# Moving 12 of 31 depthwise convolution taps from TensorE to VectorE in a two-layer hybrid decoder trunk

## The chip, the cores and the metric

The kernel runs on the 8 cores of one Trainium2 chip. Each core takes one of the 8 sequences of the batch and runs the same program on it; the cores exchange nothing. The metric is the device time in microseconds (us) of the slowest core. Engine names as in the profile: PE is TensorE, PEld its weight loads, DVE is VectorE, ACT is ScalarE, POOL is GpSimd, SP is SyncE.

## The reference

Two layers, each with a mixer, a cross-attention into 256 memory tokens and an MLP, every one between two RMS norms. The change touches only the convolution group of the mixer:

```python
SEQ = 4096; D_MODEL = 1024; DEPTH = 2; CONV_CH = 512; CONV_WIDTH = 31

def causal_depthwise_conv(u, w, b):
    out = lax.conv_general_dilated(
        u, w[:, None, :], window_strides=(1,), padding=[(CONV_WIDTH - 1, 0)],
        dimension_numbers=("NWC", "WIO", "NWC"), feature_group_count=u.shape[-1])
    return out + b

def hybrid_mixer(h, w_in, b_forget, conv_w, conv_b, conv_ln_g, conv_ln_b, w_out):
    z = h @ w_in            # columns: a 512, g 512, q 512, k 512, v 512, f 8
    ...
    u = a * jax.nn.sigmoid(g)
    u = causal_depthwise_conv(u, conv_w, conv_b)
    u = jax.nn.silu(layer_norm(u, conv_ln_g, conv_ln_b))
    ...                     # forgetting attention on q, k, v, f
    return jnp.concatenate([u, att], axis=-1) @ w_out
```

Each of the 512 channels is convolved over time with its own 31 weights.

## The kernel before

Activations lie feature-major: channels on the 128 partitions, time along the free dimension. A layer has three stages with a barrier between them: the mixer's projections with the convolution (8 tiles of NT = 512 time steps), attention with the output projection and the cross-attention (8 tiles), and the MLP (16 tiles of 256). The change is in the first stage, the loop `for j in range(NTILES)` of `layer`.

A tile j of that stage is written in this order, and each engine takes its own part of it strictly in this order; semaphores stand between the engines:

1. Four times, for a channel group cc of 128 channels: 8 matmuls for a (L386), 8 for g (L391), a sigmoid on ACT (L395), and the product `u` on DVE (L397).
2. The layer norm of the tile before, `ln_part(j-1)`: square and cast of the convolution's result `acc` (L466, L467), 8 matmuls (L469, L472), and a chain through ACT, DVE and POOL (L474 to L485), whose result goes out to memory.
3. The projections q and k (L406, 64 matmuls, evacuated by ACT at L411), v (L417, 32) and f (L426, 8), and a chain of small DVE operations on f (L434 to L443).
4. `prenorm` of tile j+1: squares on ACT (L275), 8 matmuls (L277), two activations, and 8 DVE operations that write `hT` (L286), which the projections of tile j+1 read.
5. In tile 0 only, `build_dg`: 124 DVE operations (L366), each of which scales the identity by the weights of one tap of one channel group and so gives a diagonal 128x128 matrix.
6. The convolution of tile j: for each channel group, 31 matmuls with the diagonal matrices (L456) add up in one PSUM bank, over the window `u[:, cc, k:k + NT]` shifted by the tap k. ACT then adds the bias and writes `acc` (L459). `acc` is the buffer `yraw`.

All matmul groups but those of the norms take their PSUM bank from `nextB()`, which gives out the four banks `pB` in turn. A group's first matmul waits until the group four before it has been evacuated. The first group after the four of the convolution is that of a in tile j+1.

```python
    def nextB():
        i = bstate["i"] % 4
        bstate["i"] += 1
        return pB[i], ("pB", i)
```

Of the kernel before, what the change touches and what calls it, by code (L numbers as in the profile page):

```python
# [6 lines left out]
F32 = mybir.dt.float32  # L7
BF16 = mybir.dt.bfloat16
AF = mybir.ActivationFunctionType
ALU = mybir.AluOpType  # L10
# [3 lines left out]
NT = 512  # L14
# [150 lines left out]
def build(S, L, dbg=False):  # L165
# [3 lines left out]
    P = Prog()  # L169
# [26 lines left out]
    sb = SB(nc)  # L196
    vec = sb.alloc("vec", [128, L, NV], F32)
    cstf = sb.alloc("cstf", [128, 256], F32)
    identb = sb.alloc("identb", [128, 128], BF16)
# [23 lines left out]
# [4 lines that stand above are left out]
# [8 lines left out]
    def load_w(dst, src, K, C, wkey, step=1024, kstep=None, after=()):  # L235
# [7 lines left out]
        for c0 in range(0, C, step):  # L243
# [13 lines left out]
         reads=["vec"], writes=["negb"])  # L257
# [72 lines left out]
    def layer(l, xsrc):  # L330
# [7 lines left out]
        win = sb.alloc("win", [128, KC, IN_COLS], BF16)  # L338
        u = sb.alloc("u", [128, 4, NT + 30], BF16)
        halo = sb.alloc("halo", [128, 4, 30], BF16)  # L340
        dg = sb.alloc("dg", [128, 124, 128], BF16)
        acc = yraw
        sg1 = sb.alloc("sg", [128, NT], F32)
        sg = [sg1, sg1]
# [16 lines left out]
        CW = 69  # L361
        pending = []

        def build_dg():
            for idx in range(124):
                P.op("dve", lambda e, idx=idx: e.tensor_scalar(  # L366
                    out=dg[:, idx, :], in0=identb[:], scalar1=vec[:, l, CW + idx:CW + idx + 1], scalar2=None, op0=ALU.mult),
                    reads=["identb", "vec"], writes=[("dg", idx)])
        def xload(jj, src):
            dma("sp", xt[jj % 2][:], src.rearrange("(k p) t -> p k t", p=128)[:, :, jj * NT:(jj + 1) * NT], [],  # L370
                ckeys(("xt", jj % 2)), "xl%d" % (jj % 2))
        xload(0, xsrc)
        for j in range(NTILES):
# [9 lines left out]
            for cc in range(4):  # L383
                bank_a, ka = nextB()
                for k in range(KC):
                    P.op("pe", lambda e, k=k, cc=cc, bank=bank_a: e.matmul(  # L386
                        bank[:, :], lhsT=win[:, k, cc * 128:(cc + 1) * 128], rhs=hT[:, k, :],
                        start=(k == 0), stop=(k == KC - 1)), reads=[("win", 0), ("hT", k)], writes=[ka])
                bank_g, kg = nextB()
                for k in range(KC):  # L390
                    P.op("pe", lambda e, k=k, cc=cc, bank=bank_g: e.matmul(  # L391
                        bank[:, :], lhsT=win[:, k, 512 + cc * 128:512 + (cc + 1) * 128], rhs=hT[:, k, :],
                        start=(k == 0), stop=(k == KC - 1)), reads=[("win", 0), ("hT", k)], writes=[kg])
                sgt = sg[cc % 2]
                P.op("act", lambda e, bank=bank_g, sgt=sgt: e.activation(out=sgt[:], in_=bank[:, :], func=AF.Sigmoid),  # L395
                     reads=[kg], writes=["sg"])
                P.op("dve", lambda e, bank=bank_a, sgt=sgt, cc=cc: e.tensor_tensor(  # L397
                    out=u[:, cc, 30:30 + NT], in0=bank[:, :], in1=sgt[:], op=ALU.mult),
                    reads=[ka, "sg"], writes=[("u", cc)])
            if pending:  # L400
                pending.pop(0)()
            for which, col0, dst in (("q", 1024, Qm), ("k", 1536, Km)):
                for c in range(4):
                    bank, bk = nextB()
                    for k in range(KC):
                        P.op("pe", lambda e, k=k, c=c, bank=bank, col0=col0: e.matmul(  # L406
                            bank[:, :], lhsT=win[:, k, col0 + c * 128:col0 + (c + 1) * 128], rhs=hT[:, k, :],
                            start=(k == 0), stop=(k == KC - 1)), reads=[("win", 1), ("hT", k)], writes=[bk])
# [3 lines left out]
                         reads=[bk], writes=[("qk", c % 2)])  # L412
                    dma("sp", dst[c * 128:(c + 1) * 128, T0:T0 + NT], qs_[:], [("qk", c % 2)], [("scr", which)], "qkst%d" % (c % 2))
            for sbk in range(4):
                bank, bk = nextB()
                for k in range(KC):
                    P.op("pe", lambda e, k=k, sbk=sbk, bank=bank: e.matmul(  # L417
                        bank[:, :], lhsT=hT[:, k, sbk * 128:(sbk + 1) * 128], rhs=win[:, k, 2048:2560],
                        start=(k == 0), stop=(k == KC - 1)), reads=[("win", 2), ("hT", k)], writes=[bk])
                blk = 4 * j + sbk  # L420
                P.op("act", lambda e, bank=bank, blk=blk: e.activation(
                    out=Vaug[:, blk, :, 0:64], in_=bank[:, :].rearrange("p (h d) -> p h d", h=8), func=AF.Copy),
                    reads=[bk], writes=["Vaug"])
            bank, bk = nextB()
            for k in range(KC):
                P.op("pe", lambda e, k=k, bank=bank: e.matmul(  # L426
                    bank[0:8, :], lhsT=win[:, k, 2560:2568], rhs=hT[:, k, :],
                    start=(k == 0), stop=(k == KC - 1)), reads=[("win", 2), ("hT", k)], writes=[bk])
            P.op("act", lambda e, bank=bank: e.activation(out=fs[:], in_=bank[0:8, :], func=AF.Exp, scale=-1.0, bias=negb[:, l:l + 1]),
                 reads=[bk, "negb"], writes=["fs"])  # L430
# [4 lines left out]
                out=csn[:], data0=ones8[:], data1=fs[:], initial=init, op0=ALU.mult, op1=ALU.add),  # L435
                reads=["fs", "ones8", ("cs", (j + 1) % 2)], writes=[("cs", j % 2)])
# [7 lines left out]
                 reads=["DK"], writes=["DQ"])  # L444
# [4 lines left out]
            if j == 0:  # L449
                build_dg()  # L450
            if j > 0:
                P.op("pool", lambda e: e.tensor_copy(out=u[:, :, 0:30], in_=halo[:]), reads=["halo"], writes=["u_halo"])
            for cc in range(4):
                bank, bk = nextB()
                for k in range(31):
                    P.op("pe", lambda e, cc=cc, k=k, bank=bank: e.matmul(  # L456
                        bank[:, :], lhsT=dg[:, cc * 31 + k, :], rhs=u[:, cc, k:k + NT], start=(k == 0), stop=(k == 30)),
                        reads=[("u", cc), "u_halo", ("dg", cc * 31 + k)], writes=[bk])
                P.op("act", lambda e, cc=cc, bank=bank: e.activation(  # L459
                    out=acc[:, cc, :], in_=bank[:, :], func=AF.Identity, bias=vec[:, l, 56 + cc:57 + cc]),  # L460
                    reads=[bk, "vec"], writes=[("acc", cc)])
            P.op("pool", lambda e: e.tensor_copy(out=halo[:], in_=u[:, :, NT:NT + 30]),
                 reads=[("u", 0), ("u", 1), ("u", 2), ("u", 3)], writes=["halo"])
            def ln_part(T0=T0):
# [401 lines left out]
    for l in range(L):  # L866
        layer(l, xsrc)
        xsrc = xb
# [100 lines left out]
```

How the kernel before makes its waits and increments, by code:

```python
        def run(eng_name, eng):  # L109
            waited = {}
            for o in per_eng[eng_name]:
                req = {}
                for j in o["need"]:
                    s, v = ops[j]["sig"]
                    key = id(s)
                    if v > req.get(key, (None, 0))[1]:
                        req[key] = (s, v)
                for key, (s, v) in req.items():
                    if waited.get(key, 0) >= v:
                        continue
                    eng.wait_ge(s, v)
                    waited[key] = v
                if o["fn"] is None:
                    continue
                ins = o["fn"](eng)
                if o["dma_key"] is not None:
                    ins.then_inc(o["sig"][0], 16)
                elif o["signal"]:
                    ins.then_inc(o["sig"][0], 1)
```

## Time and profile before

| | us |
|---|---|
| median of 2 timed runs (lowest, highest) | 6737.05 (6691.07, 6783.03) |
| the profiled execution, its time | 6594.34 |
| its span on the slowest core, core 5 | 6592.5 |
| spans of the eight cores | 6552.2 to 6592.5 |
| busy in the span: PE, DVE, ACT, POOL | 5272.2, 1823.9, 2503.1, 1396.2 |
| first stage of the first layer, to the first matmuls of attention | about 776 |

The span is the time from the first to the last instruction of one core. The profiled execution is 2.1% faster than the median of the timed runs; its mean granted TensorE clock was 0.832 to 0.840 of 2.4 GHz on the eight cores. A busy time is the union of an engine's instructions, and the engines overlap, so busy times do not add up to the span.

### The profile page before, as it was taken

The numbers are of one execution on the slowest core, as the hardware profiler recorded it, in microseconds if no ns is written. First come the engines' busy times: TensorE is split into PE (matmuls) and PEld (weight loads), VectorE is DVE, ScalarE is ACT, GpSimd is POOL, SyncE is SP. The second block draws the span as 40 slices with busy tenths as digits, with TensorE's granted clock in tenths as the row PEclk, the third lists the DMA queues.
The fourth block names the chain that finished last, engine by engine and source line by source line (L and its number), as shares of the span: only waits on it lengthen the run. The fifth ranks groups of instructions, "written<-read, shape, count | busy, mean of one in ns | idle before, by whom it ended". The sixth has DMA issues, their size and how long they took to land.

```text
span 6592.5 us, 109127 instructions; the slowest of 8 cores (6552.2 to 6592.5 us)
## 1 busy us (share of the span) xinstructions
PE 5272.2 (80%) x36784; PEld 3259.2 (49%) x36784; DVE 1823.9 (28%) x3156; ACT 2503.1 (38%) x5169; POOL 1396.2 (21%) x1509
## 2 busy tenths in 40 slices
PE   6888547888895699998968884577888947899898
PEld 2333223444442577777723332234444425777777
DVE  3222124333324112222142221343333241222222
ACT  1333223556662233333323332235666612332332
POOL 0000013222223122222200001233222231222222
PEclk8899767777777799999989997778777767999999
DMA  3111131111112601001031113212111125110100
GB/s 82 46 46 33 44 67 53 55 52 55 55 42 53 101 27 40 27 27 40 20 84 46 46 33 70 44 57 68 53 53 40 38 65 90 33 33 27 40 27 27
DMA packets 176344, 319.06 MB, mean 48 GB/s; under 512 B 8368, under 2 KB 95248, under 8 KB 174672
## 3 DMA queue, kind: packets, MB, share of 16 engines
q1 hardware_dynamic: 126400, 188.31, 9.7%
q0 software_dynamic: 49408, 123.77, 8.4%
q8 instruction: 316, 5.18, 0.3%
q14 instruction: 220, 1.80, 0.1%
HBM read 275.25 MB, written 93.45 MB: 56 GB/s over the span
## 4 chain that ended last, share of the span: by engine, by line
PE 66%; DMA 11%; DVE 8%; issue 6%; ACT 5%; POOL 3%; another core or an unknown queue 0%; DVEq 0%; SPq 0%; ACTq 0%; POOLq 0%
PE pB L825 14%; PE pB L811 11%; PE pB L707 8%; PE pB L314 7%; PE pB L456 7%; PE pO L731 6%; DMA kst<-Km 2%; DVE yraw L300 2%; DVE yr L844 2%; PE pB L406 2%; PE pB L386 2%; PE pB L391 2%; PE pB L417 2%; DMA wdn<-w_down 1%; DMA wup<-w_up 1%
## 5 line engine op out<-in xcount | busy, mean ns | idle before, releaser
L717 ACT ACTIVATE pt<-pB 128x512 bf16<-128x512 f32 (+3 forms) x2304 | 1169.2, 580 | 867.7 <-PE pO L731 611.9
L707 PE MATMUL pB<-qtile,kst 70*128 70x512 bf16 (+3 forms) x2304 | 1045.6, 467 | 237.6 <-DMA kst<-Kd 234.6
L811 PE MATMUL pB<-h,wup 128*128 128x256 bf16 x8192 | 984.0, 284 | 210.1 <-ACT rtmp L815 175.0
L811 PEld LDWEIGHTS pB<-h,wup 128*128 128x128 bf16 x8192 | 828.4, 102 | 359.3 <-issue 227.7
L825 PE MATMUL pB<-rT,wdn 128*128 128x256 bf16 x8192 | 951.8, 280 | 25.5 <-DMA wdn<-w_down 25.4
L825 PEld LDWEIGHTS pB<-rT,wdn 128*128 128x128 bf16 x8192 | 821.4, 100 | 149.7 <-issue 28.0
L731 PEld LDWEIGHTS pO<-Vaug,pt 128*128 128x128 bf16 x8448 | 582.2, 113 | 607.2 <-issue 433.9
L731 PE MATMUL pO<-Vaug,pt 128*128 128x65 bf16 x8448 | 772.3, 220 | 79.6 <-ACT pt L717 70.7
L815 ACT ACTIVATE rtmp<-pB 128x256 bf16<-128x256 f32 x1024 | 383.6, 384 | 791.0 <-PE pB L811 495.2
L322 POOL TENSOR_TENSOR sq<-yraw 128x512 bf16<-128x512 f32 x256 | 262.4, 1039 | 1415.1 <-DVE yraw L321 1337.3
L456 PE MATMUL pB<-u,dg 128*128 128x512 bf16 x1984 | 450.4, 390 | 15.0 <-DVE dg L366 15.0
L844 DVE SCALAR_TENSOR_TENSOR yr<-yr,vec,rsb 128x256 f32<-128x256 f32 x256 | 201.6, 856 | 908.2 <-ACT rsb L842 908.2
L847 POOL TENSOR_TENSOR x<-x,yr 128x256 f32<-128x256 f32 x256 | 195.3, 763 | 1206.7 <-DVE yr L844 1161.0
L300 DVE SCALAR_TENSOR_TENSOR yraw<-yraw,vec,rstd 128x512 f32<-128x512 f32 x256 | 328.6, 1333 | 344.2 <-ACT rstd L297 334.1
L818 POOL TENSOR_TENSOR rT<-rtmp 128x256 bf16<-128x256 bf16 x512 | 312.4, 616 | 486.7 <-ACT rtmp L815 469.5
L828 ACT ACTIVATE yr<-pB 128x256 f32<-128x256 f32 x256 | 98.3, 384 | 792.8 <-PE pB L825 792.8
L707 PEld LDWEIGHTS pB<-qtile,kst 70*128 70x128 bf16 x2304 | 264.0, 115 | 272.4 <-issue 255.2
L818 DVE TENSOR_TENSOR rT<-rtmp 128x256 bf16<-128x256 bf16 x512 | 173.9, 345 | 793.9 <-ACT rtmp L815 722.3
L483 POOL TENSOR_TENSOR yraw<-yraw,nmr 128x512 f32<-128x512 f32 x64 | 98.0, 1558 | 1258.0 <-DVE yraw L481 1258.0
L303 POOL TENSOR_TENSOR xt<-xt,yraw 128x512 f32<-128x512 f32 x160 | 266.2, 1693 | 339.2 <-DVE yraw L300 339.2
L406 PE MATMUL pB<-hT,win 128*128 128x512 bf16 x1024 | 266.6, 426 | 79.7 <-ACT qk L411 78.4
L456 PEld LDWEIGHTS pB<-u,dg 128*128 128x128 bf16 x1984 | 196.9, 99 | 265.0 <-issue 63.6
(128 smaller groups left out, 4673.7 us busy)
## 6 DMA issues: line engine op xcount, KB each, us to landing
xt<-xT SPq DMA_DIRECT2D x16, 2048.0 KB, 12.2
xa<-xt POOLq DMA_DIRECT2D x16, 2048.0 KB, 7.7
x<-xa SPq DMA_DIRECT2D x32, 1024.0 KB, 5.7
xt<-xb SPq DMA_DIRECT2D x16, 2048.0 KB, 11.5
wup<-w_up POOLq DMA_DIRECT2D x8, 2048.0 KB, 35.1
wdn<-w_down POOLq DMA_DIRECT2D x8, 2048.0 KB, 49.5
xb<-x POOLq DMA_DIRECT2D x16, 1024.0 KB, 6.2
yT<-x POOLq DMA_DIRECT2D x16, 1024.0 KB, 5.1
```

The costliest lines, as they stand in the source:

```text
L300: P.op("dve", lambda e, kc=kc: e.scalar_tensor_tensor(out=yraw[:, kc, :], in0=yraw[:, kc, :], scalar=gcol(l, gbase, kc), in1=rstd[:], op0= ...
L314: P.op("pe", lambda e, k=k, oc=oc, bank=bank: e.matmul(bank[:, :], lhsT=wt[:, k, col0 + oc * 128:col0 + (oc + 1) * 128], rhs=rhs_of(k), st ...
L406: P.op("pe", lambda e, k=k, c=c, bank=bank, col0=col0: e.matmul(bank[:, :], lhsT=win[:, k, col0 + c * 128:col0 + (c + 1) * 128], rhs=hT[:, ...
L456: P.op("pe", lambda e, cc=cc, k=k, bank=bank: e.matmul(bank[:, :], lhsT=dg[:, cc * 31 + k, :], rhs=u[:, cc, k:k + NT], start=(k == 0), sto ...
L707: P.op("pe", lambda e, bank=bank, ks_=ks_, kb=kb, n0=n0, h=h, diag=diag, qt_=qt_, koff=koff: e.matmul(bank[:, n0:NT], lhsT=ks_[0:70, koff ...
L717: P.op("act", lambda e, bank=bank, ptt=ptt, n0=n0: e.activation(out=ptt[:, n0:NT], in_=bank[:, n0:NT], func=AF.Exp), reads=[bk], writes=[( ...
L731: P.op("pe", lambda e, ptt=ptt, qs=qs, kb=kb, h=h, first=first, lastmm=lastmm, ov=ov: e.matmul(ov[:, qs, 0:65], lhsT=ptt[:, qs * 128:(qs + ...
L811: P.op("pe", lambda e, k=k, fc=fc, bank=bank: e.matmul(bank[:, 0:NT2], lhsT=wup[:, k, fc * 128:(fc + 1) * 128], rhs=h2[:, k, :], start=(k ...
L815: P.op("act", lambda e, rt=rt, bank=bank: e.activation(out=rt[:], in_=bank[:, 0:NT2], func=AF.Relu), reads=[bkey], writes=[("rtmp", fc % 4)])
L818: P.op(eng, lambda e, rt=rt, fc=fc: e.tensor_tensor(out=rT[:, fc, :], in0=rt[:], in1=rt[:], op=ALU.mult), reads=[("rtmp", fc % 4)], writes ...
L825: P.op("pe", lambda e, k=k, oc=oc, bank=bank: e.matmul(bank[:, 0:NT2], lhsT=wdn[:, k, oc * 128:(oc + 1) * 128], rhs=rT[:, k, :], start=(k ...
L844: P.op("dve", lambda e, kc=kc: e.scalar_tensor_tensor(out=yr2[:, kc, :], in0=yr2[:, kc, :], scalar=gcol(l, 48, kc), in1=rsb[:], op0=ALU.mu ...
```

## The change

Of the 31 taps of a channel group, the first 19 (`KPE`) stay on PE as diagonal matmuls; the last 12 (`KDV`) go to DVE, which adds them up in a new f32 buffer `accD` in SBUF, one operation per tap and channel group over 512 columns. The first of them takes in the bias. `build_dg` makes 76 matrices instead of 124. The evacuation of each PSUM bank goes from ACT to DVE, which adds bank and `accD` into `acc`; those four additions are written after all 48 DVE tap operations.

```diff
+        KPE, KDV = 19, 12
+        dg = sb.alloc("dg", [128, 4 * KPE, 128], BF16)
+        accD = sb.alloc("accD", [128, 4, NT], F32)
...
+            cbanks = []
             for cc in range(4):
                 bank, bk = nextB()
-                for k in range(31):
+                cbanks.append((bank, bk))
+                for k in range(KPE):
                     P.op("pe", lambda e, cc=cc, k=k, bank=bank: e.matmul(
...
-                P.op("act", lambda e, cc=cc, bank=bank: e.activation(
-                    out=acc[:, cc, :], in_=bank[:, :], func=AF.Identity, bias=vec[:, l, 56 + cc:57 + cc]),
-                    reads=[bk, "vec"], writes=[("acc", cc)])
...
+            for ki, k in enumerate(range(KPE, KPE + KDV)):
+                for cc in range(4):
+                    wcol = vec[:, l, CW + cc * 31 + k:CW + cc * 31 + k + 1]
+                    if ki == 0:
+                        P.op("dve", lambda e, cc=cc, k=k, wcol=wcol: e.tensor_scalar(
+                            out=accD[:, cc, :], in0=u[:, cc, k:k + NT], scalar1=wcol, scalar2=vec[:, l, 56 + cc:57 + cc],
+                            op0=ALU.mult, op1=ALU.add), reads=[("u", cc), "u_halo", "vec"], writes=[("accD", cc)])
+                    else:
+                        P.op("dve", lambda e, cc=cc, k=k, wcol=wcol: e.scalar_tensor_tensor(
+                            out=accD[:, cc, :], in0=u[:, cc, k:k + NT], scalar=wcol, in1=accD[:, cc, :],
+                            op0=ALU.mult, op1=ALU.add), reads=[("u", cc), "u_halo", ("accD", cc)], writes=[("accD", cc)])
+            for cc in range(4):
+                bank, bk = cbanks[cc]
+                P.op("dve", lambda e, cc=cc, bank=bank: e.tensor_tensor(
+                    out=acc[:, cc, :], in0=bank[:, :], in1=accD[:, cc, :], op=ALU.add),
+                    reads=[bk, ("accD", cc)], writes=[("acc", cc)])
```

DVE's queue from the `hT` of tile 2 to the layer norm of tile 1, in the kernel before (u is the product, yraw the convolution's result):

```order
L286 SCALAR_TENSOR_TENSOR hT_55<-xt_9_51,vec_43,rstd_53 128x512 [waits d_xl0,s_act,s_pe]
L286 SCALAR_TENSOR_TENSOR hT_55<-xt_9_51,vec_43,rstd_53 128x512 [waits s_pe] x7
L397 TENSOR_TENSOR u_60<-pB,sg_63 128x512 [waits s_pe,s_act,s_pool]
L397 TENSOR_TENSOR u_60<-pB,sg_63 128x512 [waits s_pe,s_act] x3
L467 CAST uo_66<-yraw_54 128x2048 [waits d_ust]
```

and in the kernel after:

```order
L286 SCALAR_TENSOR_TENSOR hT_55<-xt_9_51,vec_43,rstd_53 128x512 [waits d_xl0,s_act,s_pe]
L286 SCALAR_TENSOR_TENSOR hT_55<-xt_9_51,vec_43,rstd_53 128x512 [waits s_pe] x7
L468 TENSOR_SCALAR accD_63<-u_60,vec_43 128x512 [waits s_pool]
L468 TENSOR_SCALAR accD_63<-u_60,vec_43 128x512 x3
L472 SCALAR_TENSOR_TENSOR accD_63<-u_60,vec_43,accD_63 128x512 [waits s_dve] x44
L477 TENSOR_TENSOR yraw_54<-pB,accD_63 128x512 [waits s_pe,s_dve] x4
L400 TENSOR_TENSOR u_60<-pB,sg_64 128x512 [waits s_pe,s_act,s_pool]
```

52 operations have come in between `hT` of one tile and `u` of the next.

PE's queue from the norm matmuls to the first projections of tile 1, in the kernel before:

```order
L277 MATMUL pA<-sq_52,onesD_47 128x512 [waits s_act] x8
L456 MATMUL pB<-u_60,dg_62 128x512 [waits s_dve,s_pool]
L456 MATMUL pB<-u_60,dg_62 128x512 [waits s_dve] x123
L386 MATMUL pB<-hT_55,win_59 128x512 [waits s_act]
L386 MATMUL pB<-hT_55,win_59 128x512 x7
```

and in the kernel after, where the same lines of the projections are L389 and L394:

```order
L277 MATMUL pA<-sq_52,onesD_47 128x512 [waits s_act] x8
L461 MATMUL pB<-u_60,dg_62 128x512 [waits s_dve,s_pool]
L461 MATMUL pB<-u_60,dg_62 128x512 [waits s_dve] x75
L389 MATMUL pB<-hT_55,win_59 128x512 [waits s_dve]
L389 MATMUL pB<-hT_55,win_59 128x512 x7
L394 MATMUL pB<-hT_55,win_59 128x512 [waits s_dve]
```

48 matmuls are gone, and the first projection of the next tile, which waited for ACT's evacuation of its bank, now waits for DVE's.

## Rows read from the trace of the kernel before

**Rows 1.** Stretch: us, busy (x) of PE, PEld, DVE, ACT, POOL, PEclk, DMA, GB/s.
```profile
0.00:776.00 776.00, 612.21 (x2464) 251.91 (x2464) 198.35 (x340) 248.54 (x352) 66.54 (x56) 0.88 0.18 47
```

**Rows 2.** Timeline (start, length, engine, line), core 5, tile 2 of layer 1.
```profile
277.52 9.53 PE L406 MATMUL pB<-hT,win 128*128 128x512 bf16 x32 [5.58 <-ACT qk L411]
...
300.70 0.68 DVE L439 TENSOR_TENSOR r<-cs,DK 8x512 f32<-8x512 f32 x1
301.49 0.41 DVE L440 CAST DK<-r 8x512 bf16<-8x512 f32 x1
...
303.17 26.98 PE L456 MATMUL pB<-u,dg 128*128 128x512 bf16 x124
305.01 5.39 DVE L286 SCALAR_TENSOR_TENSOR hT<-xt,vec,rstd 128x512 bf16<-128x512 f32 x8 [1.09 <-ACT rstd L282]
...
329.99 1.89 PE L386 MATMUL pB<-hT,win 128*128 128x512 bf16 x8
335.75 0.69 DVE L397 TENSOR_TENSOR u<-pB,sg 128x512 bf16<-128x512 f32 x1 [25.35 <-ACT sg L395]
```

**Rows 3.** The chain that ended last, in order of time, same tile.
```profile
299.82 3.51 PE pA L277 x7
303.33 26.82 PE pB L456 x124
330.15 1.73 PE pB L386 x8
```

**Rows 4.** Groups by line and shape, core 5: busy, mean ns, idle before.
```profile
L366 DVE TENSOR_SCALAR dg<-identb,vec 128x128 bf16<-128x128 bf16 x248 | 40.5, 252 | 0.0
...
L467 DVE CAST uo<-yraw 128x2048 bf16<-128x2048 f32 x16 | 19.5, 1218 | 39.5 <-ACT yraw L459 39.5
```

**Rows 5.** All instructions of L300: ns min/median/max.
```profile
L300 DVE SCALAR_TENSOR_TENSOR yraw<-yraw,vec,rstd x256: 737/1634/1762, 906.4 to 5389.3; 128x512 f32<-128x512 f32 x128
```

**Rows 6.** Timeline, core 5, tiles 0 and 1 of layer 1.
```profile
108.26 5.39 DVE L286 SCALAR_TENSOR_TENSOR hT<-xt,vec,rstd 128x512 bf16<-128x512 f32 x8 [1.41 <-ACT rstd L282]
113.56 20.25 DVE L366 TENSOR_SCALAR dg<-identb,vec 128x128 bf16<-128x128 bf16 x124
...
213.50 5.39 DVE L286 SCALAR_TENSOR_TENSOR hT<-xt,vec,rstd 128x512 bf16<-128x512 f32 x8 [1.13 <-ACT rstd L282]
...
148.42 2.27 PE L386 MATMUL pB<-hT,win 128*128 128x512 bf16 x8
...
244.25 2.25 PE L386 MATMUL pB<-hT,win 128*128 128x512 bf16 x8
```

**Rows 7.** Timeline, core 5, last tile of layer 1.
```profile
730.46 0.55 DVE L443 TENSOR_SCALAR DQ<-DK 8x1536 bf16<-8x1536 bf16 x1 [0.17 <-DVE DK L442]
...
750.65 1.91 ACT L466 ACTIVATE csq<-yraw 128x2048 bf16<-128x2048 f32 x1
```

**Rows 8.** Timeline, core 5, tiles 0 and 6 of layer 2.
```profile
3402.24 20.24 DVE L366 TENSOR_SCALAR dg<-identb,vec 128x128 bf16<-128x128 bf16 x124
...
3920.89 5.39 DVE L286 SCALAR_TENSOR_TENSOR hT<-xt,vec,rstd 128x512 bf16<-128x512 f32 x8 [1.28 <-ACT rstd L282]
...
3431.02 1.89 PE L386 MATMUL pB<-hT,win 128*128 128x512 bf16 x8
...
3946.89 1.89 PE L386 MATMUL pB<-hT,win 128*128 128x512 bf16 x8
```

**Rows 9.** Busy time by stretch, core 5: a convolution; after a wait of PE.
```profile
303.17:330.15 26.98, 26.98 (x126) 12.13 (x125) 5.97 (x10) 3.38 (x5) 0.00 (x0) 1.00 0.26 80
...
277.50:282.50 5.00, 4.98 (x12) 1.78 (x13) 0.00 (x0) 1.05 (x3) 0.00 (x0) 0.50 0.46 157
```

**Rows 10.** Busy time of one stretch, first row core 0, second core 5.
```profile
133.00:250.00 117.00, 98.08 (x419) 41.37 (x416) 29.47 (x37) 43.27 (x58) 11.64 (x10) 0.93 0.10 32
...
133.00:250.00 117.00, 106.84 (x393) 42.48 (x392) 20.46 (x31) 34.22 (x49) 6.66 (x6) 0.79 0.10 32
```

More of the change, by code:

```diff
@@ L340, in layer @@
         halo = sb.alloc("halo", [128, 4, 30], BF16)
-        dg = sb.alloc("dg", [128, 124, 128], BF16)
+        KPE, KDV = 19, 12
+        dg = sb.alloc("dg", [128, 4 * KPE, 128], BF16)
+        accD = sb.alloc("accD", [128, 4, NT], F32)
         acc = yraw
@@ L364, in build_dg @@
         def build_dg():
[L365 to L368, printed above, removed]
+            for cc in range(4):
+                for k in range(KPE):
+                    P.op("dve", lambda e, cc=cc, k=k: e.tensor_scalar(
+                        out=dg[:, cc * KPE + k, :], in0=identb[:], scalar1=vec[:, l, CW + cc * 31 + k:CW + cc * 31 + k + 1],
+                        scalar2=None, op0=ALU.mult), reads=["identb", "vec"], writes=[("dg", cc * KPE + k)])
         def xload(jj, src):
@@ L452, in layer @@
                 P.op("pool", lambda e: e.tensor_copy(out=u[:, :, 0:30], in_=halo[:]), reads=["halo"], writes=["u_halo"])
+            cbanks = []
             for cc in range(4):
                 bank, bk = nextB()
-                for k in range(31):
+                cbanks.append((bank, bk))
+                for k in range(KPE):
                     P.op("pe", lambda e, cc=cc, k=k, bank=bank: e.matmul(
-                        bank[:, :], lhsT=dg[:, cc * 31 + k, :], rhs=u[:, cc, k:k + NT], start=(k == 0), stop=(k == 30)),
-                        reads=[("u", cc), "u_halo", ("dg", cc * 31 + k)], writes=[bk])
-                P.op("act", lambda e, cc=cc, bank=bank: e.activation(
-                    out=acc[:, cc, :], in_=bank[:, :], func=AF.Identity, bias=vec[:, l, 56 + cc:57 + cc]),
-                    reads=[bk, "vec"], writes=[("acc", cc)])
+                        bank[:, :], lhsT=dg[:, cc * KPE + k, :], rhs=u[:, cc, k:k + NT], start=(k == 0), stop=(k == KPE - 1)),
+                        reads=[("u", cc), "u_halo", ("dg", cc * KPE + k)], writes=[bk])
+            for ki, k in enumerate(range(KPE, KPE + KDV)):
[9 more added lines that the diff above has]
+                            op0=ALU.mult, op1=ALU.add), reads=[("u", cc), "u_halo", ("accD", cc)], writes=[("accD", cc)])
+            for cc in range(4):
+                bank, bk = cbanks[cc]
+                P.op("dve", lambda e, cc=cc, bank=bank: e.tensor_tensor(
+                    out=acc[:, cc, :], in0=bank[:, :], in1=accD[:, cc, :], op=ALU.add),
+                    reads=[bk, ("accD", cc)], writes=[("acc", cc)])
             P.op("pool", lambda e: e.tensor_copy(out=halo[:], in_=u[:, :, NT:NT + 30]),
```

## The prediction

> **What bounds the kernel now.** I read the busy time by stretch first, then the timeline of one steady tile, then the chain that ended last over the same tile. The change lies in the first stage of a layer, about 776 us of the 6592.5 us span, and again in the second layer. There PE is busy for 612 of 776 us and DVE for 198 [rows 1]: PE is the bound, DVE looks three quarters idle. The timeline of tile 2 says where DVE is idle: its last large work before the next `u` is the eight `hT` operations, which start 1.84 us after the convolution has begun, and it then waits 25.35 us [rows 2]. The chain goes through the norm matmuls, then all 124 convolution matmuls (26.82 us, so 0.2163 us each), then straight into L386 of the next tile [rows 3]. So a convolution matmul that goes away shortens the path by 0.2163 us, as long as PE may then go on. ACT's evacuation keeps up with it: L386 starts when the last convolution matmul is through.
>
> **What the change takes off PE.** 48 matmuls less per tile: 48 x 0.2163 = 10.4 us, 16 tiles, 166 us. That would be the whole gain if nothing took their place. PE would be through with a convolution after 76 x 0.2163 = 16.4 us.
>
> **What it puts on DVE.** Per tile 4 single-source operations, 44 with two sources, and 4 additions out of PSUM, over 512 columns each. The trace has no operation with a bf16 and an f32 source into f32; the nearest are the eight of L286 (two f32 sources and a scalar per partition, into bf16). After eight of them the next operation starts 5.30 us on (108.26 to 113.56) [rows 6], so 0.6625 us each: 44 x 0.6625 = 29.15 us. For the four single-source ones, L366 has 252 ns at 128 columns and L467 1218 at 2048 [rows 4]; a straight line gives 445 ns at 512, less the 0.09 us by which such operations overlap (L366: 252 ns long, 20.25/124 = 163 ns apart [rows 4, 6]), so 0.36 each and 1.4 us; the other bound is 0.66 each, 2.6 us. The addition out of PSUM is like L397, 0.69 us [rows 2]. Together 31.2 us from the start of the first to the end of the first addition, against 16.4 us of PE work beside it.
>
> **Where it waits.** The order decides this. All four convolution groups take a bank, there are four banks, and the next group is L386's. In the changed kernel that matmul waits for DVE's first addition, and the addition is queued behind all 48 tap operations, which are queued behind the eight of `hT`. Behind the waiting matmul stands all of PE's next tile; ACT's sigmoids, `u` and the layer norm wait for that. So the next tile now starts at: start of `hT` + 5.30 + 1.4 + 29.15 + 0.69 = start of `hT` + 36.5 us.
> - Tile 2 of layer 1: 305.01 + 36.5 = 341.5 instead of 329.99, so 11.5 us later, with PE standing still for some 22 us (from 319.6). The four tiles after it have the same rows, within 0.3 us: 5 x 11.5 = 57.5.
> - Tile 0: DVE builds 76 matrices, 76 x 0.163 = 12.4 us, then 31.2: 113.56 + 43.6 = 157.2 instead of 148.42, 8.8 later [rows 6]. PE begins with the first matrix, as before, so the 48 matrices saved shorten only the DVE side.
> - Tile 1: 213.50 + 36.5 = 250.0 instead of 244.25, 5.8 later; PE was slower here on this core [rows 6, 10].
> - Tile 7: no `hT` follows. The taps start behind L443, at about 730.9; with four additions (0.69 and three times 0.6) the convolution is complete at 730.9 + 1.4 + 29.15 + 2.5 = 764.0, where L466 began at 750.65 [rows 7]: 13.3 later, all of it ahead of the barrier.
> - Layer 2: tile 0 at 3402.24 + 43.6 = 3445.8 instead of 3431.02, 14.8; tile 6 at 3957.4 instead of 3946.89, 10.5 [rows 8]. With the five tiles between, which lie between 10.5 and 11.5, 6 x 11 = 66; the last tile 13.3.
>
> Sum: 8.8 + 5.8 + 57.5 + 13.3 = 85.4 in layer 1 and 94.1 in layer 2, together 180 us later. The 166 us saved are inside this: they turn into waiting.
>
> **The clock behind the wait.** In the convolution the granted clock is 1.00, the 2.4 GHz level; after a wait of 5.58 us PE comes back at 0.50, the 1.2 GHz level, for about 5 us [rows 2, 9]. The 32 matmuls there take 9.53 us instead of 32 x 0.2163 = 6.92: 2.6 us lost. The new wait is 22 us, ahead of 64 matmuls, in 14 tiles (the last tile of a layer has no projections behind it): 14 x 2.6 = 36 us. The lower bound is 0; the upper one is all 64 at the lower level, 13.8 us a tile, which no stretch here is near. I take 36.
>
> **What costs nothing.** ACT loses four evacuations per tile, during which PE waited for nothing. The four additions on DVE cost 0.6 us apart behind the first, while a group of eight matmuls in the next tile takes 1.73 us [rows 3], so only the first holds PE. POOL has nothing to do during a convolution (0.00 busy in [rows 9]), so the taps should not meet the slowdown that L300 shows, whose fastest takes 737 ns and whose median, with POOL adding beside it, 1634 [rows 5]. DMA has slack. Attention and the MLP are untouched.
>
> **Forecast:** 180 + 36 = 216 us more. On the profiled execution, 6594 + 216 = 6810, or 3.3% slower. The timed median of before is 2.1% above that execution; 6737 + 216 = 6953, and I say 6950.
>
> **The rivals.**
> - *DVE takes two elements at a time.* A bf16 source might let a tap pass in less time. The single-source cast L440 takes 0.41 us where the two-source L439 takes 0.68 [rows 2], 0.27 less for the same 512 columns. With 0.39 per tap the next tile starts at `hT` + 5.30 + 1.4 + 17.2 + 0.69 = `hT` + 24.6: 329.6 in tile 2, where it started before at 329.99. Tile 0 of layer 1, tile 1 and most of layer 2 would come 1 to 6 us early, the last tiles 1 us late, and PE would still wait about 10 us and restart at the lower level. All of it is within 25 us of nothing: 6737, not slower. It decides at 0.40 us per tap. Against it: all two-source rows of the trace are at 0.66 to 0.69. The Trainium skill (VectorE: DVE Perf Modes, "What auto-detection actually checks") says that an operation with two tensor sources takes two elements per cycle only if every tensor is 16-bit. `accD` is f32, so by that rule this rival is out; no row here has a two-source operation with one bf16 and one f32 source. Chance 0.04.
> - *The taps are slower than `hT`.* Each of the 44 waits on a semaphore of DVE itself, for the one four back. Where an operation waits for the one just before it, they are 0.79 us apart (L439 to L440) [rows 2]. At that distance, 44 x 0.13 = 5.6 us more per tile, 90 us in all: 7043. Against it: four back is through 1.9 us earlier, and L286 waits on semaphores too. Chance 0.12.
> - *PE runs at a lower clock in this stage, so that less is lost.* Over one stretch core 5 was granted 0.79 where core 0 was granted 0.93 [rows 10], and tile 1 lost only 5.8 us there, because the slower convolution hid more of the taps. With such a clock all along, a layer loses 8.8 + 6 x 5.8 + some 7 = 51 us, 102 in both, and at most 36 at the restarts: about 6860, on both sides of 2%. For it: the timed runs are slower than the profiled one. Against it: core 0 and five others like it, at 0.92 or 0.93. Chance 0.10.
> - *The freed PE time is a gain.* If L386 did not wait for DVE, 166 us would go: 6571. The bank order speaks against it. Chance 0.02.
>
> **How the numbers follow.** The forecast has 0.72. Range: from 6800 (the profiled execution's own level with the forecast's sum, or the low-clock case less a little) to 7060 (slow taps on the median's level); it holds the first, the third and most of the second case. Two per cent is about what a measurement of this kernel can tell from no change. Slower by over 2%: 0.72 + 0.12 + half of 0.10 = 0.89; within 2%: 0.09; faster: 0.02.
>
> **What would show it.** In the profile of after: a wait of PE for DVE `yraw` of 20 to 24 us ahead of L389 in each tile; taps at 0.66 us apart, 29 us for 44; a tile period some 14 us longer (11.5 and 2.6); a granted clock near 0.5 in the first microseconds of L389; DVE busy by about 16 x 33 = 530 us more, PE by about 166 us less but for the slow restarts. I am wrong if L389 starts before the 48 taps are through, or if a tap takes 0.4 us or less.

## The result and the profile after

The change makes the kernel slower: the ratio, after to before, is 1.030 (95% interval 1.028 to 1.032). The medians are 6935.5 us (11 runs, 6763.0 to 7048.8) against 6693.0 us (10 runs, 6564.6 to 6972.9); the medians contain executions in which the cores of a die ran at a lower clock, and the ratios here and below leave these out. The profiled execution took 6773.4 us, 179 us more than that of before.

The page of the changed kernel (busy us, share of the span, instructions):

```profile
span 6771.8 us, 108867 instructions; the slowest of 8 cores (6723.2 to 6771.8 us)
## 1 busy us (share of the span) xinstructions
PE 5092.8 (75%) x36016; PEld 3170.8 (47%) x36016; DVE 2342.4 (35%) x3892; ACT 2461.4 (36%) x5105; POOL 1396.0 (21%) x1509
```

PE is busy for 179 us less and DVE for 519 us more, and the span is 179 us longer. Where PE stands still is told by what waited for L477, the additions out of PSUM (core 1, the slowest):

```profile
L477 DVE TENSOR_TENSOR yraw<-pB,accD x64: 669/674/684, 148.1 to 4210.0; 128x512 f32<-128x512 f32 x64
...
  PE pB L389: 310.7, 14
```

14 waits, 310.7 us in all: 22.2 us in the mean, one ahead of each tile but the first of a layer. The timeline of tile 2 of layer 1 answers to [rows 2]:

```profile
302.59 1.27 DVE L437 TENSOR_TENSOR_SCAN cs<-ones,cs,fs 8x512 f32<-8x512 f32 x1 [24.64 <-ACT fs L434]
...
307.18 17.41 PE L461 MATMUL pB<-u,dg 128*128 128x512 bf16 x76
...
309.07 5.39 DVE L286 SCALAR_TENSOR_TENSOR hT<-xt,vec,rstd 128x512 bf16<-128x512 f32 x8 [1.29 <-ACT rstd L282]
314.37 1.91 DVE L468 TENSOR_SCALAR accD<-u,vec 128x512 f32<-128x512 bf16 x4
316.20 29.23 DVE L472 SCALAR_TENSOR_TENSOR accD<-u,vec,accD 128x512 f32<-128x512 bf16 x44
345.35 2.47 DVE L477 TENSOR_TENSOR yraw<-pB,accD 128x512 f32<-128x512 f32 x4
346.18 3.57 PE L389 MATMUL pB<-hT,win 128*128 128x512 bf16 x8 [21.59 <-DVE yraw L477]
349.55 2.01 PE L394 MATMUL pB<-hT,win 128*128 128x512 bf16 x8
351.39 1.89 PE L389 MATMUL pB<-hT,win 128*128 128x512 bf16 x8
...
364.79 1.02 PE L487 MATMUL pO<-uo,onesC 128*128 128x512 bf16 x4 [2.88 <-DVE uo L485]
365.65 1.03 PE L490 MATMUL pO<-csq,onesC 128*128 128x512 bf16 x4
...
366.52 7.07 PE L409 MATMUL pB<-hT,win 128*128 128x512 bf16 x32
366.86 0.69 DVE L493 TENSOR_TENSOR rl<-pO,nmr 128x512 f32<-128x512 f32 x1 [2.21 <-PE pO L490]
...
405.56 17.71 PE L461 MATMUL pB<-u,dg 128*128 128x512 bf16 x76
```

Follow DVE's queue downwards: `hT`, four single-source taps, 44 two-source taps at 29.23 us, the additions, without a gap between them; 0.8 us after the first addition starts, PE starts the next tile, 39.0 us after the convolution's start, against 26.8 before [rows 2]. From one convolution to the next it is 98.4 us, against 85.4 before. DVE does have a long pause in this tile: it waits 24.64 us for ACT's result for f, ahead of L437, but that is before the convolution, and the taps are queued behind it.

The first eight matmuls then take 3.57 us instead of 1.89. The granted clock of that stretch, as in [rows 9]:

```profile
346.00:349.50 3.50, 3.32 (x8) 1.17 (x9) 1.83 (x4) 0.00 (x0) 0.00 (x0) 0.50 0.00 0
```

0.50 is the 1.2 GHz level, after 21.6 us in which PE did nothing.

### The profile page after: what moved, and what is told of

It reads as the page before. It is cut to its first block, busy times and chain, and to the rows that moved or that the text cites. A ratio compares the mean times of both kernels' runs of the same rounds, so it can differ in the third digit from the quotient of the medians.

```text
span 6771.8 us, 108867 instructions; the slowest of 8 cores (6723.2 to 6771.8 us)
## 1 busy us (share of the span) xinstructions
PE 5092.8 (75%) x36016; PEld 3170.8 (47%) x36016; DVE 2342.4 (35%) x3892; ACT 2461.4 (36%) x5105; POOL 1396.0 (21%) x1509
## 4 chain that ended last, share of the span: by engine, by line
PE 58%; issue 12%; DVE 11%; DMA 9%; ACT 5%; POOL 3%; another core or an unknown queue 0%; DVEq 0%; ACTq 0%; SPq 0%; POOLq 0%
PE pB L843 14%; PE pB L829 10%; PE pB L725 8%; PE pB L314 7%; PE pO L749 6%; DVE yraw L300 2%; PE pB L409 2%; DVE yr L862 2%; DMA kst<-Km 2%; PE pB L389 2%; PE pB L394 2%; PE pB L420 2%; DVE accD L472 1%; DMA wdn<-w_down 1%; DMA wup<-w_up 1%
## 5 line engine op out<-in xcount | busy, mean ns | idle before, releaser
L472 DVE SCALAR_TENSOR_TENSOR accD<-u,vec,accD 128x512 f32<-128x512 bf16 x704 | 467.7, 741 | 0.0
L300 DVE SCALAR_TENSOR_TENSOR yraw<-yraw,vec,rstd 128x512 f32<-128x512 f32 x256 | 328.6, 1333 | 345.2 <-ACT rstd L297 345.2
L389 PE MATMUL pB<-hT,win 128*128 128x512 bf16 x512 | 147.4, 440 | 323.5 <-DVE yraw L477 310.7
L409 PE MATMUL pB<-hT,win 128*128 128x512 bf16 x1024 | 255.3, 413 | 83.3 <-ACT qk L414 83.3
```

The source lines that it names most:

```text
L300: P.op("dve", lambda e, kc=kc: e.scalar_tensor_tensor(out=yraw[:, kc, :], in0=yraw[:, kc, :], scalar=gcol(l, gbase, kc), in1=rstd[:], op0= ...
L472: P.op("dve", lambda e, cc=cc, k=k, wcol=wcol: e.scalar_tensor_tensor(out=accD[:, cc, :], in0=u[:, cc, k:k + NT], scalar=wcol, in1=accD[:, ...
```

## The experiments

Ratios are to the kernel before, which ran beside each. The edits are shown against the changed kernel, but for the second, which starts from the kernel before; "..." marks lines left out.

### 1. All 31 taps on TensorE, and the 12 on VectorE beside them

```diff
-                for k in range(KPE):
+                for k in range(31):
...
-                        bank[:, :], lhsT=dg[:, cc * KPE + k, :], rhs=u[:, cc, k:k + NT], start=(k == 0), stop=(k == KPE - 1)),
+                        bank[:, :], lhsT=dg[:, cc * KPE + k % KPE, :], rhs=u[:, cc, k:k + NT], start=(k == 0), stop=(k == 30)),
...
```

> The changed kernel, with all 31 diagonal matmuls per channel group put back on TensorE beside the 12 taps on VectorE; the 12 taps are thus counted with other weights on top (the diagonal matrices of 19 taps are used again), so the output is another one. If VectorE's queue sets the start of the next tile, nothing changes against the changed kernel: the first projection starts 36.5 us after the start of hT, TensorE's wait ahead of it shrinks from 22 to about 12 us, and the ratio to before stays at 1.03 (1.025 to 1.035). If TensorE's work counted, 48 x 0.2163 x 16 = 166 us would come on top: 1.055.

The profiled execution took 6777.7 us, where the changed kernel took 6773.4 and the four fastest executions of before 6566 to 6574 us: 1.03, and not 1.055. It is a single execution, so there is no ratio with an interval; a difference of 166 us would still be seen. The timeline of a middle tile (core 5):

```profile
324.38 28.20 PE L461 MATMUL pB<-u,dg 128*128 128x512 bf16 x124
326.26 5.39 DVE L286 SCALAR_TENSOR_TENSOR hT<-xt,vec,rstd 128x512 bf16<-128x512 f32 x8 [1.28 <-ACT rstd L282]
...
363.38 3.57 PE L389 MATMUL pB<-hT,win 128*128 128x512 bf16 x8 [10.80 <-DVE yraw L477]
```

L389 starts 39.0 us after the convolution's start, as with 76 matmuls. 768 matmuls more (48 in each of 16 tiles) cost nothing that shows: they fill the wait (10.8 us instead of 21.6). In the changed kernel TensorE's part of the convolution is off the path.

### 2. TensorE's saving alone

```diff
-        dg = sb.alloc("dg", [128, 124, 128], BF16)
+        KPE = 19
+        dg = sb.alloc("dg", [128, 4 * KPE, 128], BF16)
...
-                for k in range(31):
+                for k in range(KPE):
...
```

> The kernel before, with only the first 19 taps: 12 of 31 taps are left out altogether, so the output lacks them. It gives the saving on TensorE alone, without VectorE's share. If the convolution's matmuls lie on the path in full: 16 x 10.4 = 166 us less, ratio to before 0.975 (0.970 to 0.980). If something else (the eight hT operations, the clock) takes part of it: 0.985 to 1.0.

The ratio is 0.9755 (0.9733 to 0.9777), about 160 us less (146 to 175), where 166 were expected. Within that interval, the removed matmuls were on the path in full. This is what the change could have brought, and what it turns into waiting.

### 3. ScalarE frees the banks at once

```diff
+                P.op("act", lambda e, cc=cc, bank=bank: e.activation(
+                    out=acc[:, cc, :], in_=bank[:, :], func=AF.Copy),
+                    reads=[bk], writes=[("acc", cc)])
...
-                    out=acc[:, cc, :], in0=bank[:, :], in1=accD[:, cc, :], op=ALU.add),
+                    out=acc[:, cc, :], in0=acc[:, cc, :], in1=accD[:, cc, :], op=ALU.add),
...
```

> The changed kernel, with ScalarE copying each convolution bank to SBUF as soon as it is full, and VectorE adding accD to it afterwards from SBUF. The banks are then free 16.5 us after the convolution's start. If the wait is only for the banks, the next tile starts there and the change becomes a gain of up to 2.5% (0.975). If VectorE's queue is the cause, the wait moves by four matmul groups: TensorE does the first four groups (6.9 us) and then waits for VectorE's u, which is queued behind the taps and the additions; that gives back about 3 us per tile, 42 us in all: ratio about 1.024 (1.018 to 1.030).

The profiled execution took 6724.9 us, 48.5 less than the changed kernel's and 1.024 times the four fastest of before (6566 to 6574 us), as expected; again it is a single execution, without an interval. PE's timeline (core 3):

```profile
301.64 17.81 PE L461 MATMUL pB<-u,dg 128*128 128x512 bf16 x76
...
319.28 1.89 PE L389 MATMUL pB<-hT,win 128*128 128x512 bf16 x8
...
324.46 1.89 PE L394 MATMUL pB<-hT,win 128*128 128x512 bf16 x8
...
343.05 3.57 PE L389 MATMUL pB<-hT,win 128*128 128x512 bf16 x8 [16.70 <-DVE u L400]
```

With free banks the next tile starts as soon as the convolution ends, does four groups (two of L389, two of L394), and then waits 16.7 us for `u`, which is queued behind the taps. The banks are only the first thing that meets DVE's queue; behind them stands the next.

### 4. and 5. The same taps, written where VectorE was idle

The taps become a function, called behind the layer norm of the tile before; the copy of the 30 old columns of `u` moves to the start of the tile.

```diff
+        KPE, KDV, NE = 19, 12, 9
...
+            if j > 0:
+                P.op("pool", lambda e: e.tensor_copy(out=u[:, :, 0:30], in_=halo[:]), reads=["halo"], writes=["u_halo"])
             for cc in range(4):
                 bank_a, ka = nextB()
...
+            dve_taps(0, NE)
             for which, col0, dst in (("q", 1024, Qm), ("k", 1536, Km)):
...
             cbanks = []
             for cc in range(4):
...
+            dve_taps(NE, KDV)
```

`dve_taps(0, NE)` stands ahead of the projections q and k, `dve_taps(NE, KDV)` behind `hT` and the convolution's matmuls. NE is 9 in run 4 and 12 in run 5.

> The changed kernel, with 9 of the 12 VectorE taps written right behind the layer norm of the tile before, where VectorE waited 25 us, and 3 behind hT; the copy of the 30 old columns goes to the start of the tile. If the order alone makes the change slower, TensorE no longer waits for VectorE ahead of the projections and the saving comes out: 16 x 10.4 = 166 us less than before, ratio 0.975 (0.970 to 0.982). If VectorE's load itself is what costs (contention, a lower clock), it stays above 1.0.

The ratio is 0.9743 (0.9697 to 0.9789). Core 5, one tile:

```profile
283.11 5.39 DVE L286 SCALAR_TENSOR_TENSOR hT<-xt,vec,rstd 128x512 bf16<-128x512 f32 x8 [1.27 <-ACT rstd L282]
288.42 8.04 DVE L416 SCALAR_TENSOR_TENSOR accD<-u,vec,accD 128x512 f32<-128x512 bf16 x12
296.37 1.88 DVE L480 TENSOR_TENSOR yraw<-pB,accD 128x512 f32<-128x512 f32 x3
298.17 1.89 PE L391 MATMUL pB<-hT,win 128*128 128x512 bf16 x8
...
322.20 6.32 POOL L504 TENSOR_TENSOR yraw<-yraw,nmr 128x512 f32<-128x512 f32 x4 [23.45 <-DVE yraw L502]
325.93 3.80 DVE L412 TENSOR_SCALAR accD<-u,vec 128x512 f32<-128x512 bf16 x4
...
329.64 21.29 DVE L416 SCALAR_TENSOR_TENSOR accD<-u,vec,accD 128x512 f32<-128x512 bf16 x32
...
351.67 1.27 DVE L452 TENSOR_TENSOR_SCAN cs<-ones,cs,fs 8x512 f32<-8x512 f32 x1 [0.73 <-ACT fs L449]
```

The same 48 operations now end before they are needed: in this tile PE goes from the convolution into L391 (L389 in the changed kernel) without a wait and at the full clock, and the 25 us that DVE waited for f's activation have become 0.73. In the whole trace of this core PE waits for DVE ahead of L391 three times, 14.2 us in all (11.7 for `hT`, 2.5 for `yraw`), against 310.7. The four single-source taps, which now run in part beside POOL's additions, take 3.80 us instead of 1.91; nothing waits for them.

> As the version with 9 taps early, but with all 12 ahead of the chain on f. VectorE is then through with the taps 6 us after f's activations are ready, so that hT begins 6 us later, some 8 us after the convolution's start, and ends at 13.5, still ahead of the convolution's end at 16.5; the first addition follows at 14.2. If only what is queued ahead of the additions matters, the time is that of the version with 9 early: 0.975 (0.970 to 0.980). If the later hT or the later chain on f holds something, it is above 0.98.

The ratio is 0.9741 (0.9723 to 0.9758), the same. The chain on f and `hT` start later, and L391 does not wait for them. Both versions beat the kernel before by 2.6%, and the changed kernel, by the two ratios, by some 5.4% (0.974 / 1.030), with as many operations on each engine. The order alone turns a loss into a gain.

### 6. Fewer taps on VectorE, in the order of the change

```diff
-        KPE, KDV = 19, 12
+        KPE, KDV = 25, 6
```

> The changed kernel with 25 taps on TensorE and 6 on VectorE, in the order of the change. If the start of the next tile is the later of TensorE's 4 x 25 x 0.2163 = 21.6 us and VectorE's queue (1.84 + 5.30 + 1.83 + 20 x 0.6625 + 0.69 = 22.9 us after the convolution's start), it comes 3.9 us earlier than the 26.8 of before, in 14 tiles, with no long wait of TensorE and so no restart at the lower clock: about 60 us less than before, ratio 0.991 (0.987 to 0.995). If a split convolution were dear for another reason (VectorE's work beside TensorE's), it would be at or above 1.0.

The ratio is 0.9924 (0.9892 to 0.9955): a little faster, where 0.991 was expected. Core 6:

```profile
277.76 21.79 PE L461 MATMUL pB<-u,dg 128*128 128x512 bf16 x98
...
286.73 13.34 DVE L472 SCALAR_TENSOR_TENSOR accD<-u,vec,accD 128x512 f32<-128x512 bf16 x20
299.98 2.48 DVE L477 TENSOR_TENSOR yraw<-pB,accD 128x512 f32<-128x512 f32 x4
300.82 1.89 PE L389 MATMUL pB<-hT,win 128*128 128x512 bf16 x8 [1.27 <-DVE yraw L477]
```

The next tile starts 23.1 us after the convolution's start (22.9 forecast), between 26.8 before and 39.0 in the changed kernel. DVE is late by 1.27 us only (13 such waits, 27.8 us in this core's trace), and after this one PE goes on at the full clock. (The row counts 98 matmuls; the kernel issues 100, and some records are missing.)

### 7. Partial sums in bf16

```diff
-        accD = sb.alloc("accD", [128, 4, NT], F32)
+        accD = sb.alloc("accD", [128, 4, NT], BF16)
```

> The changed kernel with accD in bf16, so that both tensor sources and the destination of the 44 operations have 16 bits (the partial sums are rounded to bf16 after each tap). If a scalar_tensor_tensor passes two such elements at a time, a tap is 0.40 us after the one before, the wait ahead of the next tile shrinks by 44 x 0.26 = 11.6 us to about 10 us, and the ratio to before is near 1.0 (0.995 to 1.008). If it passes one element at a time whatever the type, the taps stay at 0.66 us and the ratio at 1.03.

Only DVE's and PE's rows are read from the profiled execution, which took 6904.3 us at a mean granted clock of 0.792 on this core; the eight operations of L286 take 5.39 us in it, as in the other traces. Core 7:

```profile
314.57 1.38 DVE L468 TENSOR_SCALAR accD<-u,vec 128x512 bf16<-128x512 bf16 x4
315.87 29.24 DVE L472 SCALAR_TENSOR_TENSOR accD<-u,vec,accD 128x512 bf16<-128x512 bf16 x44
345.03 2.48 DVE L477 TENSOR_TENSOR yraw<-pB,accD 128x512 f32<-128x512 f32 x4
...
345.86 3.57 PE L389 MATMUL pB<-hT,win 128*128 128x512 bf16 x8 [20.67 <-DVE yraw L477]
```

29.24 us for 44 taps, where f32 took 29.23. The fastest execution took 6762.0 us, against 6763.0 for the fastest of the changed kernel. The type of the partial sums makes no difference to the two-source operation; the single-source one does get faster (1.38 us for four instead of 1.91).

## Why the prediction was right

The forecast was 3.3% slower, 6950 us; measured are 3.0% and a median of 6935.5 us. The mechanism was the one that the runs show; two terms of the sum were off, and part of the agreement in the total is luck.

- **What bounds the kernel, and PE's saving.** 166 us were forecast for the removed matmuls; run 2 gave about 160 (146 to 175). They were on the path, as the chain of [rows 3] said.
- **DVE's price.** 0.6625 us a tap, from the eight of L286 [rows 6], held for other types of operands: from the first of the 44 taps to the first addition it is 29.15 us (316.20 to 345.35), as forecast. The single-source taps came to 1.83 us instead of 1.4 (they are 539 ns long with the f32 destination and 408 ns with the bf16 one of run 7, and the rows between which I drew the line had a bf16 destination too), 0.43 us a tile, 7 us in all.
- **The wait and its place.** PE was to stand still for some 22 us ahead of L389, waiting for the first addition; it stood 21.6 us in this tile and 22.2 in the mean of core 1. From the start of a convolution to L389 it is 38.9 or 39.0 us in every tile but the first of a layer, on all eight cores. Run 1 shows that TensorE's work no longer counts, runs 4 and 5 that the place in DVE's queue is the cause, and run 3 that it is the queue and not the bank alone.
- **The clock.** The lower level after the wait was forecast from a stretch behind a wait of 5.6 us, at 2.6 us a tile and 36 us in all. This term was mis-sized. In tile 2, L389 and L394 lost 5.21 - 3.46 = 1.75 us (from 346.18 to 351.39, against two times 1.73 in [rows 3]), and the layer norm took 1.14 us less, because its eight matmuls ran mostly at the lower level before and at the higher one after. From the first matmul of L469 to DVE's L475, which is on the path, it was 3.21 us before:

```profile
261.46 1.32 PE L469 MATMUL pO<-uo,onesC 128*128 128x512 bf16 x4 [2.88 <-DVE uo L467]
262.58 1.91 PE L472 MATMUL pO<-csq,onesC 128*128 128x512 bf16 x4
...
264.67 0.69 DVE L475 TENSOR_TENSOR rl<-pO,nmr 128x512 f32<-128x512 f32 x1 [3.35 <-PE pO L472]
```

  and it is 2.07 us after (364.79 to 366.86). But this tile is a favourable one. Two tiles later, on the same core, the layer norm runs at the lower level after the change too:

```profile
562.06 1.87 PE L487 MATMUL pO<-uo,onesC 128*128 128x512 bf16 x4 [2.88 <-DVE uo L485]
563.72 1.58 PE L490 MATMUL pO<-csq,onesC 128*128 128x512 bf16 x4
```

  Both kernels have tiles of either kind: over the eight cores and both layers this stretch is above 2.5 us in 71 of 112 tiles before and in 53 of 112 after. The size of the term is therefore read from all tiles. From the first projection to the next convolution it is 56.96 us before and 58.76 after, the mean of 96 tiles (those behind the convolutions of tiles 1 to 6 of a layer). That is 1.8 us a tile, some 25 us in 14 tiles in place of 36.
- **The sum.** 216 with these two corrections is 216 - 11 + 7 = 212 us. The first stages can be measured by themselves, as the mean of the eight cores: from the start to the first matmul of attention 788.5 us before and 894.5 after, 106 more; in layer 2, from the first convolution to the first matmul of attention, 677.9 and 790.9, 113 more. Together 219 us: for the stages that the change touches, the sum held. One more error is small beside it: tiles 0 and 1 of layer 1 (8.8 and 5.8) were read on core 5, which ran them at a lower clock before [rows 10]; it has 87 us more in that stage, cores 0 to 3, 6 and 7 have 108 to 114.
- **The rest of the kernel.** The forecast took attention and the MLP as untouched and put them at nothing. They came out shorter: from the first matmul of attention to the first convolution of layer 2 it is 2595.2 us before and 2578.1 after, and from that of layer 2 to the end 2508.6 and 2489.9, again as the mean of the eight cores. That is 36 us less, and so the spans grow by 183 us in the mean, from 131 on core 5 to 220 on core 1. It is not a chance of one execution: the two stretches together are 5104 us before and 5106 in run 2, and between 5056 and 5081 in the changed kernel and in runs 1, 3, 4, 5 and 6, which all have taps on DVE and the buffer `accD`. No run here shows the cause. Without it the mean span would have grown by 219 us or 3.3%, the forecast itself; with it, it grew by 2.8%. It is part of the gain of runs 4, 5 and 6 too: in run 5, 162 us come from the first stages and some 30 from the rest.
- **The median.** 6950 was built on the two timed runs then shown, whose median was 6737; the median of ten is 6693.0, and the medians rose by 243 us where 216 were forecast. The two errors nearly cancel, so that 6950 lies within 15 us of 6935.5 by luck. The ratio is the better test.
- **The rivals.** Two elements at a time: out, and out also where all operands have 16 bits (run 7), where the Trainium skill (VectorE: DVE Perf Modes, "What auto-detection actually checks") leaves it open: its condition on 16-bit tensors was met, and no step up came (29.24 us for 44 taps); the page adds that an operation is capped by what the firmware enables. Taps slowed by their semaphore waits: no, 0.6625 us apart. A lower clock hiding the taps: not in the profiled execution, where L389 starts 39 us after the convolution on every core, against 26.6 to 28.0 before in nearly all tiles; a stage at a lower clock all along was not tested. A gain: that is runs 4 and 5, by another order.

## What to carry to other kernels

An engine that is idle for three quarters of a stage can still be the wrong place for work: what counts is where its queue is idle, and what is queued behind the new work. Before moving 31 us of work to it, write down the stretches between its waits, put the work into the longest one whose inputs are ready, and give it a share that ends before the other engine's. If the producer's and the helper's parts meet in an operation that also frees a buffer, the helper's whole queue stands on the producer's path.

## What was not expected of the hardware

- A two-source operation with a scalar per partition follows the one before it after 0.6625 us per 512 columns, whether its sources and destination are f32, f32 and bf16 (L286, 5.30 us for eight), bf16, f32 and f32 (29.15 us for 44), or all bf16 (29.16 us for 44, 315.87 to 345.03 in run 7). The single-source multiply-add with a bf16 source is 539 ns long into f32, and four of them take 1.91 us, against 1.38 us into bf16.
- The same four single-source operations took 3.80 us where POOL's additions (L504) ran beside part of them (run 4), twice what they take in the changed kernel.
- After the wait of 21.6 us the first nine or so matmuls ran at the 1.2 GHz level. After a wait of 1.27 us (run 6) the level did not fall. The layer norm's matmuls behind a wait of 2.88 us ran at either level, and a slow restart before them does not decide it: on the slower side are tiles of the kernel before, without such a restart, and the tile of run 3, 12.6 us after one (3.55 us from the first matmul to DVE's result, from 355.65 to 359.20); on the faster side tile 2 of the changed kernel, 18.6 us after one (2.07 us), and the tile of run 4, without one (2.06 us, from 315.02 to 317.08). What decides it is not shown. A cost of the clock that was read in one tile should be checked against the other tiles.
